# A long convolution's last inverse-transform step: from data-stationary products of 64 columns to a stationary table in two column halves, with transposes behind it

## The chip, the cores and the metric

One Trainium2 chip, 8 NeuronCores, one program on all of them. Each core has TensorE (PE), VectorE (DVE), ScalarE (ACT), GpSimd (POOL) and a DMA queue engine (SP), each with its own instruction stream, joined by semaphores. The metric is the device time in microseconds (us) of the slowest core, the median over executions.

## The reference, cut to what matters

The program is one layer of a diffusion backbone. Half of the mixed channels go through two long convolutions, one after the other, each over the whole sequence of 2048 tokens:

```python
def fft_long_conv(u, k_f, bias):
    L = u.shape[1]
    U = jnp.fft.rfft(u, n=2 * L, axis=1)
    y = jnp.fft.irfft(U * k_f[None], n=2 * L, axis=1)[:, :L]
    return y + u * bias.astype(jnp.float32)
...
    z = x1 * fft_long_conv(v, k_f[:, 0], p['hy_bias'][0])
    z = x2 * fft_long_conv(z, k_f[:, 1], p['hy_bias'][1])
```

`k_f` is the transform of a filter that a small network computes. `u` is 2048 tokens x 512 channels in float32. Around it stand an input projection, a recurrent branch, an output projection and a gated ConvFFN. Outputs are `y_prompt`, `y_sample` and the new recurrent state.

## The kernel before

The kernel runs in three parts: the input part (projections and scans), `hyena` (all long convolutions, on every core) and the tail (output projection and ConvFFN of the core's own window of tokens). The change is in `hyena`.

**Turns.** The 512 channels are four tiles of 128 (`CT = 4`), and each has two convolutions (`order` 0 and 1), so there are 8 turns. A turn writes the transform as matrix products, in these steps, each in batches that fill one PSUM bank of 128 x 512 float32 numbers: `turn_rows` (4 batches of 4 transposes), `first` (8, one product of 512 columns each, then through DRAM and back to swap axes), `second` (8, four products of 128 columns), the product with the filter on DVE and POOL, `back1` (8), `turn_pairs` (8, four transposes each) and `back2` (4). A batch is computed by PE, and ACT copies it out of PSUM into SBUF, except for `back2`: there DVE adds the biased input (`biased`), and POOL multiplies by the gate and writes `z` (`out["back2"]`). The next turn's `turn_rows` reads `z` or the next `v`.

**`back2` before** (L1353 to L1360). For batch j, each of 8 tiles of `spectrum` (128 x 128) is the stationary operand, and the table `back2_t` (128 x 64) is the moving one. `halves[order]` is 64 columns for order 0 and 12 for order 1, where only the core's own window is needed. A float32 product appears in the trace as two passes, each an LDWEIGHTS and a MATMUL, and a transpose as one.

**Interleaving.** Beside the convolution of one turn runs the filter of a later one: `taps` and `f_first` in the first half, and `f_second` (8 batches of four products of 128 columns, copied out by two ACT and two DVE instructions, with one more ACT copy in batch 0) in the second. Small batches for the context tokens (`ctx_turn`, `ctx_forward`, `ctx_back`, `ctx_taps`, `ctx_filter`) and for the conditioning vector (`ada`, `ada_turn`) are put between them. `interleave` builds one list of batches at build time, and **every engine goes through this same list in order**, doing what the batch asks of it. In the second half of a turn the list is `LAST_HALF`:

```
before: turn_pairs0 f_second0 turn_pairs1 ada3 turn_pairs2 f_second1 turn_pairs3 back2_0 f_second2
        turn_pairs4 ada_turn3 turn_pairs5 f_second3 back2_1 turn_pairs6 f_second4 turn_pairs7
        ctx_back back2_2 f_second5 back2_3 f_second6 ctx_filter f_second7
```

So ACT copies out `turn_pairs1` only after it has copied out `f_second0`. The last turn (`ONLY_CONV`) has no filter beside it.

**Banks.** Batches of `CONV_CHAIN` (40 before) take the four banks of `conv_bank` in turn: batch n waits until batch n-4 has been copied out. Filter batches take three banks of `filter_bank` in the same way.

**A product in column groups that is there already.** `ada` (L1433) and its relative of the input part (L934) use stationary operands of 32 columns and write them to four groups of 32 PSUM partitions, in the order k = 0, 1, 2, 3, 0, ... of the groups: 8 products, 16 passes.

Of the kernel before, what the change touches and what calls it, by code (L numbers as in the profile page):

```python
# [11 lines left out]
ACT = mybir.ActivationFunctionType  # L12
# [1067 lines left out]
def numbered(stage, *which):  # L1080
    return [(stage, j) for j in which]
# [3 lines left out]
              + numbered("turn_rows", 3) + numbered("first", 4, 5, 6, 7))  # L1085
CONV_MIDDLE = (numbered("second", 0, 1, 2, 3) + [x for j in range(4) for x in (("back1", j), ("second", j + 4))]
               + numbered("back1", 4, 5, 6, 7))
CONV_LAST = (numbered("turn_pairs", 0, 1, 2, 3) + numbered("back2", 0) + numbered("turn_pairs", 4, 5) + numbered("back2", 1)
             + numbered("turn_pairs", 6, 7) + numbered("back2", 2, 3))
FILTER_FIRST, FILTER_SECOND = one_ahead("taps", "f_first"), numbered("f_second", *range(8))  # L1090
CONV_CHAIN = CONV_FIRST + CONV_MIDDLE + CONV_LAST
FILTER_CHAIN = FILTER_FIRST + FILTER_SECOND
BATCHES = {"turn_rows": 4, "first": 8, "second": 8, "back1": 8, "turn_pairs": 8, "back2": 4, "taps": 8, "f_first": 8, "f_second": 8,
           "ctx_turn": 1, "ctx_forward": 1, "ctx_back": 1, "ctx_taps": 1, "ctx_filter": 1,
           "ada": LATE_PER_TURN, "ada_turn": LATE_PER_TURN}

# [38 lines left out]
def hyena(nc, sem, d, keep, finished):  # L1135


    with ExitStack() as ctx:
# [15 lines left out]
        spectrum = sb("hy_spectrum", [P, 32, P])  # L1154
        spectrum_c = sb("hy_by_channel", [P, 64, 64])
        swapped = rows[:, 8:].rearrange("p (j q) c -> p j q c", q=4)
        gated = swapped.rearrange("p j q c -> p j (q c)")

        taps = spectrum_c[:, 48:64].rearrange("p (j q h) b -> p j q (h b)", j=2, q=4)
        f_sent = sb("f_sent", [P, 4, 4, P])  # L1160
# [4 lines left out]
        back2_t, ctx_taps = sb("back2_table", [P, 64]), sb("ctx_taps", [P, 2, P])  # L1165
# [46 lines left out]
        with nc.Block() as block:  # L1212
# [79 lines left out]
            def _(pe):  # L1292
                def batch(stage, j, ct, order, turn, f_turn):
                    if (stage, j) in CONV_CHAIN:
                        at = CONV_CHAIN.index((stage, j))
                        bank = conv_bank[:, at % 4, :]
                        if at >= 4:
                            before, jb = CONV_CHAIN[at - 4]
                            pe.wait_ge(biased if before == "back2" else out[before], turn * BATCHES[before] + jb + 1)
                        elif turn:  # L1300
                            pe.wait_ge(biased, turn * 4 - 3 + at)
                    elif (stage, j) in FILTER_CHAIN:
                        at = FILTER_CHAIN.index((stage, j))
                        bank = filter_bank[:, at % 3]
                        before, jb = FILTER_CHAIN[at - 3 if at >= 3 else 21 + at]
                        if at >= 3:
                            pe.wait_ge(out[before], f_turn * 8 + (jb + 1))
                            if before == "f_second":
                                pe.wait_ge(re_ready, f_turn * 9 + (jb + 2))
                        elif turn is not None:  # L1310
                            pe.wait_ge(out[before], f_turn * 8 + (jb - 7))
                            if before == "f_second":
                                pe.wait_ge(re_ready, f_turn * 9 + (jb - 7))
# [31 lines left out]
                    elif stage == "turn_pairs":  # L1345
# [4 lines left out]
                        for q in range(4):  # L1350
                            g = 4 * j + q
                            last = pe.transpose(four(bank)[:, q], flat[:, g:4096:32], ident[:])
                    elif stage == "back2":  # L1353

                        pe.wait_ge(out["turn_pairs"], turn * 8 + 2 * j + 2)
                        if turn == 0 and j == 0:
                            pe.wait_ge(back2_loaded, 16)
                        for q in range(8):
                            last = pe.matmul(bank[:, 64 * q:64 * q + halves[order]], spectrum[:, 8 * j + q], back2_t[:, :halves[order]],
                                             start=True, stop=True)  # L1360
                    elif stage == "taps":

                        if turn is None and j == 0:
# [81 lines left out]
            def _(act):  # L1445
                def batch(stage, j, ct, order, turn, f_turn):
# [16 lines left out]
                    elif stage == "first":  # L1463
                        act.wait_ge(mm[stage], turn * 8 + j + 1)
                        if sends_before(stage, j, turn, f_turn):

                            act.wait_ge(sent_done[j % 4], sends_before(stage, j, turn, f_turn) * 16)
                        nc.scalar.activation(sent[:, j % 4].rearrange("p q c -> p (q c)"), bank,
                                             ACT.Copy).then_inc(out[stage], 1)
                    elif stage == "f_first":  # L1470
                        act.wait_ge(mm[stage], f_turn * 8 + j + 1)
                        if sends_before(stage, j, turn, f_turn):
                            act.wait_ge(f_sent_done[j % 4], sends_before(stage, j, turn, f_turn) * 16)
                        nc.scalar.activation(f_sent[:, j % 4].rearrange("p q c -> p (q c)"), filtered,
                                             ACT.Copy).then_inc(out[stage], 1)
                    elif stage == "second":
                        act.wait_ge(mm[stage], turn * 8 + j + 1)
                        if j == 0:
                            act.wait_ge(out["back2"], turn * 4 + 4)
                        if j >= 2:  # L1480
                            act.wait_ge(slots_ready, turn * 8 + j - 1)
                        to = swapped[:, j % 2].rearrange("p q c -> p (q c)")
                        nc.scalar.activation(to[0:64], bank[64:128], ACT.Copy)
                        nc.scalar.activation(to[64:128], bank[0:64], ACT.Copy).then_inc(swap_ready, 1)  # L1484
                    elif stage == "back1":
                        act.wait_ge(mm[stage], turn * 8 + j + 1)
                        nc.scalar.activation(spectrum_c[:, 8 * j:8 * j + 8, :].rearrange("p r b -> p (r b)"), bank,
                                             ACT.Copy).then_inc(out[stage], 1)
                    elif stage == "f_second":
                        act.wait_ge(mm[stage], f_turn * 8 + j + 1)  # L1490
                        to = f_re[:, 4 * j:4 * j + 4].rearrange("p q c -> p (q c)")
                        nc.scalar.activation(to[0:64], filtered[0:64], ACT.Copy)
                        last = nc.scalar.activation(to[64:128], filtered[0:64], ACT.Copy).then_inc(re_ready, 1)
                        if j == 0:
                            act.wait_ge(re_ready, f_turn * 9 + 1)
                            nc.scalar.activation(f_re[96:97, 0], filtered[96:97, 0:P], ACT.Copy).then_inc(re_ready, 1)  # L1496
                    elif stage == "turn_pairs":
                        act.wait_ge(mm[stage], turn * 8 + j + 1)
                        nc.scalar.activation(spectrum[:, 4 * j:4 * j + 4].rearrange("p q c -> p (q c)"), bank,
                                             ACT.Copy).then_inc(out[stage], 1)  # L1500
                    elif stage == "ctx_turn":
                        act.wait_ge(mm[stage], turn + 1)
                        nc.scalar.activation(ctx_rows[:], ctx_bank[:, 0, :P], ACT.Copy).then_inc(out[stage], 1)
                    elif stage == "ctx_filter":
                        act.wait_ge(mm[stage], f_turn + 1)
                        nc.scalar.activation(ctx_f[:, 0], ctx_bank[:, 0, 0:P], ACT.Copy)
                        nc.scalar.activation(ctx_f[:, 1], ctx_bank[:, 0, P:2 * P], ACT.Copy)
                        nc.scalar.activation(ctx_f[:, 2], ctx_bank[:, 0, 0:P], ACT.Copy).then_inc(ctx_copied, 1)

                        act.wait_ge(ctx_copied, f_turn * 2 + 1)  # L1510
                        nc.scalar.activation(ctx_f[0:1, 2], ctx_f[0:1, 1], ACT.Copy).then_inc(ctx_copied, 1)
                        act.wait_ge(ctx_copied, f_turn * 2 + 2)
                        nc.scalar.activation(ctx_f[0:1, 1], ctx_f[0:1, 1], ACT.Copy, scale=0.0).then_inc(out[stage], 1)
                    elif stage == "ada":
                        act.wait_ge(mm[stage], turn * LATE_PER_TURN + j + 1)
                        if j:
                            act.wait_ge(mm["ada_turn"], turn * LATE_PER_TURN + j)
                        nc.scalar.activation(ada_rows[:], ada_sums, ACT.Copy).then_inc(out[stage], 1)
                        c = LATE_PER_TURN * turn + j + 2
                        if c < LATE_TILES:  # L1520
                            nc.scalar.dma_start(wada[c % 2][:], d["w_ada_late"][c]).then_inc(ada_loaded[c % 2], 16)
# [823 lines left out]
```

## Time and profile before

| | |
|---|---|
| Time, median of 3 executions (lowest, highest) | 1564.43 us (1561.58, 1565.41) |
| Span of the profiled execution, slowest core (core 5) | 1555.9 us |
| Median time less that span | 8.5 us |
| Spans of the 8 cores | 1528.9 to 1555.9 us |
| PE busy, PE weight loads busy | 1320.3 us (85%), 1106.2 us (71%) |
| DVE, ACT, POOL busy | 935.8, 702.5, 501.3 us |

The profiled execution is not among the three that were timed. Its span runs from its first instruction to its last one, and what lies around the span is not seen in a profile; I take it as the 8.5 us between the span and the median. In the rows a time is us from the start of the span; `PE` is a matmul or a transpose, `PEld` a load of the stationary operand. `128*128 128x64` is a stationary operand of 128 x 128 and a moving one of 128 partitions x 64 columns. The duration of a PE instruction contains its way through the array, so instructions that follow closely overlap: the start of the next group tells what a group costs.

### The profile page before, as it was taken

To read this page: it belongs to the slowest core of one execution; us is meant where nothing else is said; L and a number is where in the kernel's file an instruction comes from. 1 tells how busy PE (TensorE), PEld (TensorE's weight loads), DVE (VectorE), ACT (ScalarE), POOL (GpSimd) and SP (SyncE) were. 2 spreads that over 40 slices of the span, in tenths; PEclk is the share of its full clock that TensorE was granted. 3 is DMA by queue.
4 is the path that set the end of the run, shared out by engine and by line. 5 is a ranking of instruction groups with operands and counts; after the bars stand their busy time and mean duration, and the time that the engine had idled before them with its cause. 6 is when DMAs were issued, how large, how long until landed. Compare 5 with 4: busy or idle time off the path is not lost. (4 is left out here: it accounts for less than half of the span.)

```text
span 1555.9 us, 20737 instructions; the slowest of 8 cores (1528.9 to 1555.9 us)
## 1 busy us (share of the span) xinstructions
PE 1320.3 (85%) x7908; PEld 1106.2 (71%) x7908; DVE 935.8 (60%) x1488; ACT 702.5 (45%) x1200; POOL 501.3 (32%) x311
## 2 busy tenths in 40 slices
PE   5688899899897956899899999999688778777797
PEld 2476687687685745778687787878577677677796
DVE  5685764775685744546354454535339788888802
ACT  4663343344334524657476565757443422222231
POOL 4343223233223200313122021313315635444474
PEclk8699999899898988999999999999879898988778
DMA  8520111111110198654849294673623122223341
GB/s 276 182 82 27 62 46 33 61 48 34 62 57 24 57 284 267 197 165 140 242 138 278 83 297 142 164 226 89 199 103 109 55 94 91 99 82 113 112 151 46
DMA packets 125458, 195.22 MB, mean 125 GB/s; under 512 B 16622, under 2 KB 87662, under 8 KB 121710
## 3 DMA queue, kind: packets, MB, share of 16 engines
q1 hardware_dynamic: 102608, 144.60, 31.1%
q10 hardware_dynamic: 22752, 49.29, 9.3%
q8 instruction: 64, 1.05, 0.3%
q14 instruction: 34, 0.28, 0.1%
HBM read 146.69 MB, written 46.96 MB: 124 GB/s over the span
## 5 line engine op out<-in xcount | busy, mean ns | idle before, releaser
L1780 PE MATMUL tail_banks<-tail_in_hi,tail_w_split 128*128 128x272 f32 (+1 forms) x656 | 172.7, 346 | 51.4 <-DVE ffn_hidden L2070 38.3
L1536 POOL TENSOR_TENSOR early<-early,home 128x512 f32<-128x512 f32 x64 | 86.3, 1352 | 340.9 <-ACT early L1484 340.7
L2031 DVE SCALAR_TENSOR_TENSOR ffn_hidden<-grid,tail_early,ffn_hidden 128x256 f32<-128x256 f32 x176 | 178.1, 1012 | 6.3
L1780 PEld LDWEIGHTS tail_banks<-tail_in_hi,tail_w_split 128*128 128x128 f32 x656 | 127.2, 213 | 61.0 <-DVE ffn_hidden L2070 45.1
L1935 POOL TENSOR_TENSOR tail_w_split<-tail_early,tail_w_split 128x1024 fp32r<-128x1024 f32 (+1 forms) x45 | 123.1, 2746 | 123.1 <-ACT tail_w_split L1860 123.1
L974 PE MATMUL in_banks<-xh_rest,in_w_hi 128*128 128x512 f32 (+2 forms) x384 | 137.7, 359 | 0.0
L974 PE MATMUL in_banks<-xl_rest,in_w_hi 128*128 128x512 f32 (+2 forms) x384 | 135.2, 352 | 0.0
L974 PE MATMUL in_banks<-xh_rest,in_w_lo 128*128 128x512 f32 (+2 forms) x384 | 135.2, 352 | 0.0
L443 ACT ACTIVATE padded<-in_banks 128x384 f32<-128x384 f32 (+1 forms) x80 | 34.0, 466 | 223.0 <-PE in_banks L974 89.1
L1586 DVE TENSOR_TENSOR hy_by_channel<-filter_bank,early 128x512 f32<-128x512 f32 x64 | 44.3, 692 | 132.7 <-PE filter_bank L1369 132.5
L1780 PE MATMUL tail_banks<-tail_in_lo,tail_w_split 128*128 128x272 f32 (+1 forms) x328 | 111.5, 340 | 0.0
L1369 PEld LDWEIGHTS filter_bank<-early 128*128 128x128 f32 x512 | 67.0, 199 | 42.9 <-issue 29.0
L1023 PE MATMUL in_norm_banks<-home,gate_w 128*128 128x512 f32 (+2 forms) x160 | 71.3, 599 | 29.1 <-ACT home L496 18.6
L1593 DVE COPY home<-filter_bank 64x512 f32<-64x512 f32 x64 | 44.4, 694 | 75.9 <-ACT home L1496 52.3
L1369 PE MATMUL filter_bank<-early 128*128 128x128 f32 x512 | 71.4, 285 | 21.4 <-PEq L330 13.4
L1911 ACT ACTIVATE ffn_hidden<-ffn_hidden 128x272 f32<-128x272 f32 x22 | 9.5, 431 | 170.5 <-DVE ffn_hidden L2031 170.5
L641 DVE COPY padded<-padded 128x2 f32<-128x2 f32 x28 | 14.3, 523 | 119.9 <-ACT padded L443 118.7
L1780 PE MATMUL tail_banks<-hidden_hi,tail_w_split 128*128 128x272 f32 x352 | 80.6, 325 | 6.9 <-POOL tail_w_split L1935 4.0
L1336 PE MATMUL conv_bank<-hy_spectrum,early 128*128 128x128 f32 x512 | 72.0, 290 | 12.0 <-DMA hy_spectrum<-swap_first_dram 8.1
L1336 PEld LDWEIGHTS conv_bank<-hy_spectrum,early 128*128 128x128 f32 x512 | 66.2, 202 | 21.0 <-issue 15.4
L1023 PEld LDWEIGHTS in_norm_banks<-home,gate_w 128*128 128x128 f32 x160 | 33.2, 216 | 65.9 <-ACT home L496 31.6
L1935 POOL TENSOR_TENSOR tail_w_split<-tail_w_whole,tail_w_split 128x1024 fp32r<-128x1024 f32 (+1 forms) x22 | 59.3, 2696 | 60.3 <-ACT tail_w_split L1860 60.3
(247 smaller groups left out, 3440.8 us busy)
## 6 DMA issues: line engine op xcount, KB each, us to landing
swap_f_first_dram<-f_sent ACTq DMA_DIRECT2D x64, 256.0 KB, 6.1
f_spectrum<-swap_f_first_dram SPq DMA_DIRECT2D x64, 256.0 KB, 6.1
swap_first_dram<-hy_sent ACTq DMA_DIRECT2D x64, 256.0 KB, 4.2
hy_spectrum<-swap_first_dram SPq DMA_DIRECT2D x64, 256.0 KB, 5.5
tail_early<-w_up_in SPq DMA_DIRECT2D x29, 512.0 KB, 3.3
in_w_whole<-w_in_in SPq DMA_DIRECT2D x20, 512.0 KB, 3.7
home<-x_rows_in SPq DMA_DIRECT2D x17, 512.0 KB, 6.7
pre_dram<-in_result SPq DMA_DIRECT2D x8, 1088.0 KB, 4.8
```

What stands on the lines that cost most here:

```text
L443: last = nc.scalar.activation(padded[:, to:to + width], bank[:, first:first + width], ACT.Copy)
L641: nc.vector.tensor_copy(padded[:, at - 2:at], padded[:, at + width - 2:at + width])
L974: last = pe.matmul(by_tile(out, b), weight[:, u, k], in_block(first, rest, b, k), start=(k == 0 and j == 0), stop=(k == KM - 1 and j == 2))
L1023: pe.matmul(norm_banks[:, n % 3, :w], gate_w[:, 2 * direction + gate, :], x[:, s:s + w], start=True, stop=True).then_inc(gate_mm, 1)
L1336: last = pe.matmul(four(bank)[:, q], second_t[:, g], spectrum[:, g], start=True, stop=True)
L1369: last = pe.matmul(four(bank)[:, q], hidden[:, rt * P:rt * P + P], w3[:, f_order(order, turn)], start=True, stop=True)
L1536: nc.gpsimd.tensor_tensor(swapped[:, j % 2], swapped[:, j % 2], f_im[:, 4 * j:4 * j + 4], ALU.mult).then_inc(cross_ready, 1)
L1586: nc.vector.tensor_tensor(flat4(taps[:, j % 2]), filtered, flat4(decay[:, 4 * j:4 * j + 4]), ALU.mult).then_inc(out[stage], 1)
L1593: nc.vector.tensor_copy(to[64:128], filtered[64:128])
L1780: last = pe.matmul(out, weight[:, slot, i], value(k), start=(first and i == 0 and j == 0), stop=(final and i == tiles - 1 and j == 2))
L1935: nc.gpsimd.tensor_tensor(w_lo[:, n % SPLIT_SLOTS, :tiles], w_whole[n % WHOLE_SLOTS][:, :tiles], w_hi[:, n % SPLIT_SLOTS, :tiles].bitcast( ...
L2031: last = nc.vector.scalar_tensor_tensor(out=out, in0=source, scalar=weight, in1=out, op0=ALU.mult, op1=ALU.add)
```

## The change

`back2` becomes two batches. The new `half_back` makes the table the stationary operand, 64 columns wide, and moves the data: product q = 0 writes PSUM partitions 0 to 63 (the left half of the array's columns) and q = 1 writes 64 to 127, each with 512 moving columns, four tiles of `spectrum`. ACT copies the bank into the new `half_turned` (free space in `rows`, two buffers). `back2` is then four transposes of 128 x 128 into another bank, which DVE and POOL take as before. Both orders now compute all 64 columns of the table. `CONV_CHAIN` has 44 batches, and the list becomes:

```
after:  turn_pairs0 f_second0 turn_pairs1 half_back0 ada3 turn_pairs2 f_second1 turn_pairs3 back2_0
        half_back1 f_second2 turn_pairs4 ada_turn3 turn_pairs5 f_second3 back2_1 half_back2 turn_pairs6
        f_second4 turn_pairs7 ctx_back back2_2 half_back3 f_second5 back2_3 f_second6 ctx_filter f_second7
```

```diff
-CONV_LAST = (numbered("turn_pairs", 0, 1, 2, 3) + numbered("back2", 0) + numbered("turn_pairs", 4, 5) + numbered("back2", 1)
-             + numbered("turn_pairs", 6, 7) + numbered("back2", 2, 3))
+CONV_LAST = (numbered("turn_pairs", 0, 1) + numbered("half_back", 0) + numbered("turn_pairs", 2, 3) + numbered("back2", 0)
+             + numbered("half_back", 1) + numbered("turn_pairs", 4, 5) + numbered("back2", 1) + numbered("half_back", 2)
+             + numbered("turn_pairs", 6, 7) + numbered("back2", 2) + numbered("half_back", 3) + numbered("back2", 3))
...
+        half_turned = rows[:, :8].rearrange("p (j q) c -> p j q c", q=4)
...
@@ tensor engine
-                        if at >= 4:
+                        if at >= 4 or turn:
                             before, jb = CONV_CHAIN[at - 4]
-                            pe.wait_ge(biased if before == "back2" else out[before], turn * BATCHES[before] + jb + 1)
-                        elif turn:
-                            pe.wait_ge(biased, turn * 4 - 3 + at)
+                            pe.wait_ge(biased if before == "back2" else out[before],
+                                       (turn - (at < 4)) * BATCHES[before] + jb + 1)
...
-                    elif stage == "back2":
+                    elif stage == "half_back":
 
                         pe.wait_ge(out["turn_pairs"], turn * 8 + 2 * j + 2)
                         if turn == 0 and j == 0:
                             pe.wait_ge(back2_loaded, 16)
-                        for q in range(8):
-                            last = pe.matmul(bank[:, 64 * q:64 * q + halves[order]], spectrum[:, 8 * j + q], back2_t[:, :halves[order]],
+                        for q in range(2):
+                            last = pe.matmul(four(bank)[64 * q:64 * q + 64], back2_t[:], spectrum[:, 8 * j + q:8 * j + 8:2],
                                              start=True, stop=True)
+                    elif stage == "back2":
+                        pe.wait_ge(out["half_back"], turn * 4 + j + 1)
+                        for q in range(4):
+                            last = pe.transpose(four(bank)[:, q], half_turned[:, j % 2, q], ident[:])
...
@@ scalar engine
+                    elif stage == "half_back":
+                        act.wait_ge(mm[stage], turn * 4 + j + 1)
+                        if j >= 2:
+                            act.wait_ge(mm["back2"], turn * 4 + j - 1)
+                        nc.scalar.activation(half_turned[:, j % 2].rearrange("p q c -> p (q c)"), bank,
                                              ACT.Copy).then_inc(out[stage], 1)
```

## Rows read from the trace of the kernel before

**Rows 1.** The page: span and slowest core
```profile
span 1555.9 us, 20737 instructions; the slowest of 8 cores (1528.9 to 1555.9 us)
```

**Rows 2.** Busy us of each engine in stretches, core 5; then clock and DMA share
```profile
core 5: us, PE busy (x) PEld busy (x) DVE busy (x) ACT busy (x) POOL busy (x), PEclk, DMA share, GB/s
651.30:671.50 20.20, 20.20 (x190) 19.88 (x191) 13.89 (x23) 13.38 (x27) 5.11 (x4) 1.00 0.16 57
...
718.40:738.60 20.20, 20.20 (x190) 19.88 (x191) 12.15 (x23) 13.38 (x27) 1.55 (x4) 1.00 0.08 28
...
873.50:876.90 3.40, 3.40 (x17) 3.40 (x18) 1.70 (x3) 1.18 (x2) 0.39 (x1) 0.50 0.00 0
1010.00:1016.90 6.90, 6.90 (x35) 6.90 (x35) 2.44 (x5) 2.96 (x8) 0.39 (x1) 0.51 0.01 2
...
1136.30:1146.20 9.90, 9.90 (x48) 9.82 (x47) 0.63 (x2) 1.20 (x2) 0.78 (x2) 0.50 0.00 1
```

**Rows 3.** PE in order of time, second half of turn 0: start, us, what
```profile
652.71 0.60 PE L1352 MATMUL conv_bank<-ident,hy_by_channel 128*128 128x128 f32 x4
653.24 0.64 PE L1433 MATMUL ctx_bank<-wada_late,act_c 128*32 128x128 f32 x16
653.82 0.71 PE L1352 MATMUL conv_bank<-ident,hy_by_channel 128*128 128x128 f32 x4
...
655.26 0.61 PE L1352 MATMUL conv_bank<-ident,hy_by_channel 128*128 128x128 f32 x4
655.71 1.90 PE L1359 MATMUL conv_bank<-back_table,hy_spectrum 128*128 128x64 f32 x16
657.44 1.11 PE L1381 MATMUL filter_bank<-f_spectrum,early 128*128 128x128 f32 x8
658.39 0.60 PE L1352 MATMUL conv_bank<-ident,hy_by_channel 128*128 128x128 f32 x4
...
671.51 0.72 PE L1322 MATMUL conv_bank<-ident,hy_z 128*128 128x128 f32 x5
```

**Rows 4.** ACT in the same stretch
```profile
652.91 0.59 ACT L1492 ACTIVATE home<-filter_bank 64x512 f32<-64x512 f32 x1 [0.30 <-PE filter_bank L1381]
...
654.14 0.27 ACT L1496 ACTIVATE home<-filter_bank 1x128 f32<-1x128 f32 x1
...
654.43 0.60 ACT L1499 ACTIVATE hy_spectrum<-conv_bank 128x512 f32<-128x512 f32 x1
...
659.81 1.09 ACT L1499 ACTIVATE hy_spectrum<-conv_bank 128x512 f32<-128x512 f32 x2
```

**Rows 5.** PE timeline, input part: 16 passes of 512 columns in four column groups
```profile
18.28 1.92 PE L934 MATMUL in_banks<-wada,act_c 128*32 128x512 f32 x16 [0.19 <-DMA wada<-w_ada_in]
```

**Rows 6.** PE timeline, turn 1: two batches of `first` and what follows
```profile
677.37 1.88 PE L1328 MATMUL conv_bank<-early 128*128 128x512 f32 x4
679.09 0.61 PE L1322 MATMUL conv_bank<-ident,hy_z 128*128 128x128 f32 x4
```

**Rows 7.** PE timeline, end of turn 5, fourth `back2` first
```profile
1009.15 2.62 PE L1359 MATMUL conv_bank<-back_table,hy_spectrum 128*128 128x12 f32 x16
...
1016.88 1.06 PE L1322 MATMUL conv_bank<-ident,early 128*128 128x128 f32 x8
```

**Rows 8.** PE timeline, last turn
```profile
1096.46 0.71 PE L1396 MATMUL ctx_bank<-early 128*128 128x128 f32 x4 [2.57 <-ACT early L1503]
1098.95 1.08 PE L1433 MATMUL ctx_bank<-early,act_c 128*32 128x128 f32 x16 [1.78 <-DVEq L1619]
...
1132.64 1.85 PE L1359 MATMUL conv_bank<-back_table,hy_spectrum 128*128 128x12 f32 x16
...
1135.30 2.49 PE L1359 MATMUL conv_bank<-back_table,hy_spectrum 128*128 128x12 f32 x16
1137.64 1.95 PE L1352 MATMUL conv_bank<-ident,hy_by_channel 128*128 128x128 f32 x8
1139.38 6.84 PE L1359 MATMUL conv_bank<-back_table,hy_spectrum 128*128 128x12 f32 x32
```

More of the change, by code:

```diff
@@ L1092 @@
 FILTER_CHAIN = FILTER_FIRST + FILTER_SECOND
-BATCHES = {"turn_rows": 4, "first": 8, "second": 8, "back1": 8, "turn_pairs": 8, "back2": 4, "taps": 8, "f_first": 8, "f_second": 8,
+BATCHES = {"turn_rows": 4, "first": 8, "second": 8, "back1": 8, "turn_pairs": 8, "half_back": 4, "back2": 4, "taps": 8, "f_first": 8, "f_second": 8,
            "ctx_turn": 1, "ctx_forward": 1, "ctx_back": 1, "ctx_taps": 1, "ctx_filter": 1,
@@ L1499, in batch @@
                         nc.scalar.activation(spectrum[:, 4 * j:4 * j + 4].rearrange("p q c -> p (q c)"), bank,
+                                             ACT.Copy).then_inc(out[stage], 1)
+                    elif stage == "half_back":
[3 more added lines that the diff above has]
+                        nc.scalar.activation(half_turned[:, j % 2].rearrange("p q c -> p (q c)"), bank,
                                              ACT.Copy).then_inc(out[stage], 1)
```

## The prediction

> **What bounds the kernel now.** I first read the page for the span, 1555.9 us on core 5 [rows 1]; 1564.43 - 1555.9 leaves 8.5 us around it, which I hold fixed, so every change of the span is added to the median. Next come the busy times by stretch. In the second half of a turn, 651.3 to 671.5, PE is busy for all 20.20 of 20.2 us at a clock of 1.00 (2.4 GHz), ACT for 13.38 us, and turn 1 has the same 20.20 of 20.2 us [rows 2]. PE's instruction stream sets the length of this stretch, and the next turn begins behind it, at 671.51 [rows 3]. Every core goes through all 8 turns, so what one turn gains or loses counts 7 times, and the last turn, which has no filter work beside it, is costed by itself. Last I read PE and ACT in order of time, to see how far ACT lags behind PE.
>
> **What is taken away.** One `back2` batch is 16 passes. It starts at 655.71, and the next group starts at 657.44: 1.73 us, 0.108 per pass (its duration of 1.90 has 0.17 more, the last pass's way through the array), though its moving operand has only 64 columns [rows 3]. The following group of 8 passes takes 0.95 where 8 passes without `back2` ahead of them take 0.89 (its 1.06 less the 0.17 of the array's way), so I count 1.79 us. With 12 columns in place of 64 a batch costs about the same (duration 1.85 against 1.90) [rows 3, 8]. Per turn 4 x 1.79 = 7.2 us of PE go.
>
> **What is added on PE.** `half_back` has 2 products, 4 passes, of 512 columns. Two batches of `first` with four passes of 512 columns go from 677.37 to 679.09, 0.43 each [rows 6]. One after the other, 4 x 0.43 = 1.72 us, as much as the old batch. But 16 passes of 512 columns in four column groups take 1.92 us with the array's way, 1.75 without, where one after the other they would take 6.9 [rows 5]: four groups run at once. Two groups are the same thing, so I take 0.86 us. The bounds are 0.86 and 1.72, with 1.29 if only the inner two passes overlap. I take the low end, as the row has the same column count and the same kind of product.
>
> Going from full-width products to column groups and back costs something. The 16 passes of `ada` go from 653.24 to 653.82, 0.58 us, where four at a time need 4 x 0.108 = 0.43 [rows 3]; `turn_pairs1` ahead of it takes 0.53 against 0.45 of another such batch (655.26 to 655.71). So I add 0.10 behind each `half_back`; ahead of it PE stands anyway (below). The Trainium skill, TensorEngine Tiling, Key Properties, says that a change of the tiling mode drains TensorE. By that rule, with a drain of the 0.17 us that a pass needs beyond its issue, the eight changes would cost 1.4 us per turn; the sum goes by the rows, 0.4.
>
> The new `back2` is four transposes: 0.45 us (655.26 to 655.71) [rows 3]. A batch is then 0.86 + 0.10 + 0.45 = 1.41 us against 1.79: PE is relieved of 0.38 us, **1.5 us per turn**.
>
> **What is added on ACT, and the waits.** Each `half_back` needs an ACT copy of 128 x 512: 0.60 us, or 0.49 behind another one (two in 1.09) [rows 4]. That is 2.4 us more per turn on an engine with 13.38 of 20.2 us busy, so ACT has room in sum. What counts is the order. `half_back0` stands directly behind `turn_pairs1`, whose copy it needs, and ACT takes `f_second0` first. The handover from PE to ACT is about 0.04 us behind the modelled end of a group; from ACT back to PE I assume 0.12 (at 0.05 or 0.2 the sum would shift by 0.3 us per turn). I walk through turn 0 with these.
>
> - `half_back0`: PE has issued `turn_pairs1` by 652.71 + 0.45 = 653.16. ACT copies `f_second0` from 652.91, its third copy stands at 654.14, and `turn_pairs1` is copied from 654.43 to 655.03 [rows 4]. `half_back0` starts at 655.15: PE stands for **1.99 us**. Before, `ada3`, `turn_pairs2`, `f_second1` and `turn_pairs3` filled this time, with `back2_0` as the first batch that needed the copies. All of them are now queued behind the waiting instruction.
> - `half_back1` needs the copy of `turn_pairs3`. PE: `half_back0` to 656.11, `ada3` 0.58, `turn_pairs2` 0.55, `f_second1` 0.89, `turn_pairs3` 0.45, `back2_0` 0.45, ready at 659.03. ACT: `turn_pairs2` ends on PE at 657.41 and is copied to 658.05; `f_second1` ends at 658.3 and is copied (two of 0.59) to 659.53; `turn_pairs3` to 660.15. Start 660.27: **1.24 us**.
> - `half_back2` needs `turn_pairs5`: PE is ready at 664.56 (0.96 + 0.89 + 0.45 + 0.14 + 0.51 + 0.89 + 0.45 later), ACT has the copy at 664.64, start 664.76: **0.20 us**.
> - `half_back3` needs `turn_pairs7`: PE ready at 668.41, ACT ends `f_second4` at 668.46 and the copy at 669.1, start 669.22: **0.81 us**.
> - Behind it `back2_3` finds its copy done behind `f_second5`; four more groups put the next turn's `turn_rows` at 674.19 in place of 671.51.
>
> Waits of 4.24 us less 1.52 us of relief: **+2.7 us per turn**, which is also 674.19 - 671.51. DVE's and POOL's part of `back2` keeps its size. `z` is late by about 2 us with the batch itself, and its reader `turn_rows` is late by more. The banks bind nowhere: each batch four places back has been copied by then. The transfers of the next turn's `first` start behind `first` and move with it. Bounds: 2.0, if the copies follow one another in 0.49 throughout, and 5.9, the same walk with 1.72 us per `half_back`. Seven turns: 7 x 2.7 = **+18.9 us**.
>
> **The last turn.** At 2.4 GHz the same walk gives: wait 1.0 at `half_back0`, 0.5 at each of the next two, and at the end `turn_pairs7` copied, `half_back3`, its copy, `back2_3`; the last `back2` ends some 2.5 us sooner than before. But before, the clock is 0.50 (1.2 GHz) from 1136.3 to 1146.2 [rows 2]: `back2_1` takes 2.34 to the next group, the two `turn_pairs` 1.74, the last two `back2` 6.84 [rows 8]. At 1.2 GHz the new batches end about 1 us later than before. I take -1 us, bounds -2.5 and +1.
>
> **The clock.** In turns 3 and 5 of core 5 the clock falls at the fourth `back2`, for 3.4 us from 873.5 and 6.9 us from 1010.0 [rows 2]; both are turns with 12 moving columns. From that `back2` to the next turn 7.73 us pass [rows 7] where the durations above give 1.79 + 3 x 0.89 = 4.46: 3.3 us lost there, by length 1.7 in turn 3, 5.0 together. In turn 0 with 64 columns it did not fall [rows 2]. The change puts 512 columns in place of 12, so I expect most of this back: **-3.5 us**, bounds 0 and -5.
>
> **Sum:** +18.9 - 1 - 3.5 = +14.4, 1564.4 + 14.4 = **1579 us**. The likeliest case's own range: 7 x 2.0 - 2.5 - 5 = +6.5 to 7 x 3.2 + 1 = +23, 1571 to 1587 (0.5 per turn for the unknown of the changes of mode).
>
> **Rivals.** A difference within 0.3%, 4.7 us, is what a measurement of this kernel cannot tell from none.
>
> - *The column halves do not overlap, or only in part.* For it: in `ada` all groups have their passes spread over eight products, here each group has one product, and its two passes come in succession. Against it: [rows 5]. Fully serial: 7 x 5.9, with the last turn at +2.4 and -3.5: +40, 1604 us; in part (1.29): 7 x 4.3 + 0.7 - 3.5 = +27, 1592 us. Chance 0.12.
> - *The clock falls in the waits.* PE will idle 4.2 of 23 us, mostly in the first half of the stretch. The clock fell before 1098.95, behind idle times of 2.57 and 1.78 us [rows 8]. If it falls for 6.9 us in each of 8 turns, 3.3 us each: +26 above the sum with nothing of the 3.5 got back, 1609 us. The Trainium skill, TensorE: Matmul & The Clock Gate, Part 4, says that transposes do not count as work for the clock gate; by it the new batches have fewer counting passes. The trace speaks against the strong form, as `turn_pairs` ran at a clock of 1.00 among products [rows 2, 3]. Chance 0.07.
> - *Faster: the clock decides.* The columns keep the clock up in the last turn (-2.5 there, and the tail starts at 2.4 GHz) and in turns 3 and 5 (-5), while ACT runs closer behind PE than I walk, so that the waits are 2 us per turn in place of 4.2: 7 x 0.5 - 7.5 = -4, and -6 with the start of the tail, 1558 us. It decides once the waits are under 1.9 us per turn. Against it: the wait of 1.99 us at `half_back0` alone is fixed by ACT's order. Chance 0.07.
> - *No change that can be told:* the walk's sizes at their low ends together, about +3, 1567 us. Chance 0.08.
>
> The forecast has 0.66. With the no-change case taken in, and the serial case's nearer part, the range is 1562 to 1600. Faster 0.07, same 0.09, slower 0.84.
>
> **What the profile after would show.** Right: `half_back` with 4 passes of 592 ns that start in pairs and a busy time near 1.03 us per batch; idle time of PE ahead of its first batch near 2 us, released by ACT's copy of `turn_pairs1`, and 1.2, 0.2, 0.8 us ahead of the others; PE busy under 20 of 23 us in each second half; the distance from one turn's first `turn_rows` to the next one's longer by 2.7 us; ACT with 32 more copies of 0.6 us; a clock of 1.00 at the ends of turns 3 and 5. Wrong: batches of 1.9 us (serial), a clock of 0.5 behind the first wait (second rival), or waits that sum to under 2 us per turn.

## The result and the profile after

The changed kernel is slower: ratio of its time to that of the kernel before 1.0181 (95% interval 1.0123 to 1.0238); medians 1591.9 and 1565.4 us. Measured again, it was 1596.7 against 1574.3 us, ratio 1.0136 (1.0094 to 1.0177), that is +21 us (+15 to +28). Runs in which one half of the chip was disturbed are left out of medians and ratios. The forecast was 1579 us, +14.4, with a range of 1562 to 1600. The ratios put the kernel at 1593 and 1586 us (1564.4 times each), inside that range; the likeliest case's own range, 1571 to 1587, holds only the second.

The profile's slowest core is now core 7:

```profile
span 1605.9 us, 20305 instructions; the slowest of 8 cores (1563.6 to 1605.9 us)
...
PE 1353.6 (84%) x7652; PEld 1101.9 (69%) x7652; DVE 934.9 (58%) x1488; ACT 724.5 (45%) x1232; POOL 503.6 (31%) x311
```

Part of the longer span lies ahead of the change. In the mean of the eight cores the first `turn_pairs` starts at 658.2 us in place of 646.6, and the code ahead of it is the same. In the experiments below it starts at 659 with the changed code and at 657 with the old one on one chip, and at 650 with the changed code on another. So most of the difference goes with the chip and the run, and I compare stretches of turns, and core 5 with core 5.

The second half of a turn, and the last turn, core 5, busy times by engine:

```profile
core 5: us, PE busy (x) PEld busy (x) DVE busy (x) ACT busy (x) POOL busy (x), PEclk, DMA share, GB/s
659.13:682.52 23.39, 19.73 (x158) 15.50 (x159) 13.11 (x22) 16.11 (x31) 4.47 (x4) 1.00 0.12 38
728.67:752.11 23.44, 19.74 (x158) 15.51 (x159) 11.80 (x23) 16.11 (x31) 1.56 (x4) 1.00 0.08 28
1158.59:1172.40 13.81, 11.08 (x68) 6.80 (x68) 1.58 (x5) 6.74 (x12) 1.17 (x3) 1.00 0.00 1
```

The second halves take 23.4 us in place of 20.2 [rows 2], in all turns that no other event lengthens, and PE is busy for only 19.7 of them. PE in order of time in turn 0:

```profile
659.13 0.69 PE L1353 MATMUL conv_bank<-ident,hy_by_channel 128*128 128x128 f32 x4 [0.78 <-ACT hy_by_channel L1492]
...
660.54 0.60 PE L1353 MATMUL conv_bank<-ident,hy_by_channel 128*128 128x128 f32 x4
662.96 1.08 PE L1360 MATMUL conv_bank<-hy_spectrum,back_table 128*64 128x512 f32 x4 [1.81 <-issue]
663.97 0.65 PE L1438 MATMUL ctx_bank<-wada_late,act_c 128*32 128x128 f32 x16
664.54 0.71 PE L1353 MATMUL conv_bank<-ident,hy_by_channel 128*128 128x128 f32 x4
...
666.43 0.60 PE L1365 MATMUL conv_bank<-ident,early 128*128 128x128 f32 x4
668.14 1.08 PE L1360 MATMUL conv_bank<-hy_spectrum,back_table 128*64 128x512 f32 x4 [1.11 <-ACT hy_spectrum L1504]
...
672.13 0.60 PE L1365 MATMUL conv_bank<-ident,early 128*128 128x128 f32 x4
672.79 1.08 PE L1360 MATMUL conv_bank<-hy_spectrum,back_table 128*64 128x512 f32 x4
...
676.13 0.60 PE L1365 MATMUL conv_bank<-ident,early 128*128 128x128 f32 x4
677.40 1.08 PE L1360 MATMUL conv_bank<-hy_spectrum,back_table 128*64 128x512 f32 x4 [0.67 <-ACT hy_spectrum L1504]
...
682.52 1.06 PE L1323 MATMUL conv_bank<-ident,hy_z 128*128 128x128 f32 x8
```

And ACT at the first wait, the third copy of `f_second0`, then that of `turn_pairs1`:

```profile
660.74 0.59 ACT L1497 ACTIVATE home<-filter_bank 64x512 f32<-64x512 f32 x1 [0.30 <-PE filter_bank L1386]
...
661.97 0.27 ACT L1501 ACTIVATE home<-filter_bank 1x128 f32<-1x128 f32 x1
662.26 0.60 ACT L1504 ACTIVATE hy_spectrum<-conv_bank 128x512 f32<-128x512 f32 x1
```

Set beside [rows 3]: `back2` with 16 passes is gone, `half_back` (L1360) takes 1.01 us to the next group, and the transposes (L1365) are short. PE has issued `turn_pairs1` at 660.99 (660.54 + 0.45) and starts `half_back0` at 662.96, 1.97 us later; ACT ends the copy it needs at 662.86. Ahead of the others PE stands for 1.26, 0.21 and 0.82 us (668.14, 672.79, 677.40, each less 0.45 and the start of the `back2` before it). The profile names no releaser for the first wait of turn 0 (`issue`); that it is ACT's copy rests on the 0.10 us between the copy's end and the start. For 24 other waits on core 5, in all eight turns, it names the copy:

```profile
PE conv_bank L1360 <- ACT hy_spectrum L1504: 25.6, 24, 1.9
```

In a few turns the clock fell behind the first of these waits, with no transfer waited for. Core 3, turn 1:

```profile
736.38 1.08 PE L1360 MATMUL conv_bank<-hy_spectrum,back_table 128*64 128x512 f32 x4 [1.85 <-ACT hy_spectrum L1504]
737.39 1.03 PE L1438 MATMUL ctx_bank<-wada_late,act_c 128*32 128x128 f32 x16
738.36 1.12 PE L1353 MATMUL conv_bank<-ident,hy_by_channel 128*128 128x128 f32 x4
739.27 1.84 PE L1386 MATMUL filter_bank<-f_spectrum,early 128*128 128x128 f32 x8
740.95 0.61 PE L1353 MATMUL conv_bank<-ident,hy_by_channel 128*128 128x128 f32 x4
```

The eight passes from 739.27 take 1.68 us in place of 0.89: the granted clock was 0.50 from 737.5 to 740.8, and this second half takes 24.98 us in place of 23.45. It happened in 7 of the 56 second halves of this profile.

### The profile page after: what moved, and what is told of

It reads as the page before. It is cut to its first block and busy times, and to the rows that moved or that the text cites. A ratio compares the mean times of both kernels' runs of the same rounds, so it can differ in the third digit from the quotient of the medians.

```text
span 1605.9 us, 20305 instructions; the slowest of 8 cores (1563.6 to 1605.9 us)
## 1 busy us (share of the span) xinstructions
PE 1353.6 (84%) x7652; PEld 1101.9 (69%) x7652; DVE 934.9 (58%) x1488; ACT 724.5 (45%) x1232; POOL 503.6 (31%) x311
## 5 line engine op out<-in xcount | busy, mean ns | idle before, releaser
L1791 PE MATMUL tail_banks<-tail_in_hi,tail_w_split 128*128 128x272 f32 (+1 forms) x656 | 178.6, 356 | 45.9 <-DVE ffn_hidden L2081 35.5
L1791 PEld LDWEIGHTS tail_banks<-tail_in_hi,tail_w_split 128*128 128x128 f32 x656 | 132.9, 224 | 55.2 <-DVE ffn_hidden L2081 42.5
L974 PE MATMUL in_banks<-xh_rest,in_w_hi 128*128 128x512 f32 (+2 forms) x384 | 146.4, 381 | 0.0
L974 PE MATMUL in_banks<-xl_rest,in_w_hi 128*128 128x512 f32 (+2 forms) x384 | 143.5, 374 | 0.0
L974 PE MATMUL in_banks<-xh_rest,in_w_lo 128*128 128x512 f32 (+2 forms) x384 | 143.5, 374 | 0.0
L1023 PE MATMUL in_norm_banks<-home,gate_w 128*128 128x512 f32 (+2 forms) x160 | 76.8, 639 | 19.1 <-ACT home L496 12.4
L974 PEld LDWEIGHTS in_banks<-xh_rest,in_w_hi 128*128 128x128 f32 x384 | 80.2, 209 | 8.7
L974 PEld LDWEIGHTS in_banks<-xl_rest,in_w_hi 128*128 128x128 f32 x384 | 80.2, 209 | 8.6
L974 PEld LDWEIGHTS in_banks<-xh_rest,in_w_lo 128*128 128x128 f32 x384 | 80.1, 209 | 8.6
L138 POOL TENSOR_TENSOR in_w_hi<-in_w_whole,zero 128x1024 fp32r<-128x1024 f32 x20 | 45.3, 2265 | 126.0 <-PE in_banks L974 88.2
L1337 PE MATMUL conv_bank<-hy_spectrum,early 128*128 128x128 f32 x512 | 71.0, 287 | 15.8 <-DMA hy_spectrum<-swap_first_dram 11.5
```

The lines of the kernel that those rows point to most:

```text
L138: nc.gpsimd.tensor_tensor(wb["hi"][:, u], wb["whole"][:], wb["zero"], ALU.add).then_inc(wb["hi_ready"], 1)
L974: last = pe.matmul(by_tile(out, b), weight[:, u, k], in_block(first, rest, b, k), start=(k == 0 and j == 0), stop=(k == KM - 1 and j == 2))
L1023: pe.matmul(norm_banks[:, n % 3, :w], gate_w[:, 2 * direction + gate, :], x[:, s:s + w], start=True, stop=True).then_inc(gate_mm, 1)
L1337: last = pe.matmul(four(bank)[:, q], second_t[:, g], spectrum[:, g], start=True, stop=True)
L1791: last = pe.matmul(out, weight[:, slot, i], value(k), start=(first and i == 0 and j == 0), stop=(final and i == tiles - 1 and j == 2))
```

## The experiments

**The changed kernel again.**

> The changed kernel once more, beside the kernel before on one chip, for the size of the loss. If the loss sits in the seven second halves of the turns (+3.2 us each, measured as 23.4 against 20.2 us) and the last turn gives 1.9 us back, the ratio is near 1.013 (+20 to +22 us). If the input part, which was 11.6 us longer in the mean of the cores in the first profile of the changed kernel, is longer because of the change too, the ratio is 1.02 and the first turn_pairs again starts some 10 us later than before.

Measured: 1.0136 (1.0094 to 1.0177), +21 us; undisturbed second halves 23.4 us on all cores, last turn 13.8 on six cores and 16.7 on two. The loss is that of the stretches; the start of the first `turn_pairs` (659.0 in the mean) is 2 us later than with the old code on the same chip (657.0, in the run with 64 columns below), not some 10. The clock fell behind the first wait, without a transfer, in 5 of the 56 second halves.

**Another order of the same batches** (the list in short form).

```diff
-CONV_LAST = turn_pairs 0 1, half_back 0, turn_pairs 2 3, back2 0, half_back 1, turn_pairs 4 5,
-            back2 1, half_back 2, turn_pairs 6 7, back2 2, half_back 3, back2 3
+CONV_LAST = turn_pairs 0 1 2 3, half_back 0, turn_pairs 4 5, half_back 1, back2 0, turn_pairs 6 7,
+            half_back 2, back2 1, half_back 3, back2 2 3
```

> The changed kernel with another order of the same batches: turn_pairs 0 to 3, half_back 0, turn_pairs 4 5, half_back 1, back2 0, turn_pairs 6 7, half_back 2, back2 1, half_back 3, back2 2 3, so that two or more batches of PE stand between a copy by ScalarE and the batch that needs it. Theory of the waits: the 4.2 us in which PE stands go almost wholly, the second half of a turn takes 19.0 to 20.0 us (23.4 now, 20.2 before), and the kernel is some 5 us faster than the one before. Rival, the batches themselves cost more (the changes between full width and column groups, ScalarE's 2.4 us more per turn as the new bound): 21.5 us or more per second half, still slower than before by 7 us or more.

Measured: ratio 0.9946 (0.9914 to 0.9978), faster than before. A second half takes 19.59 us; core 0, PE:

```profile
661.30 0.68 PE L1353 MATMUL conv_bank<-ident,hy_by_channel 128*128 128x128 f32 x4 [0.78 <-ACT hy_by_channel L1492]
...
664.82 1.06 PE L1386 MATMUL filter_bank<-f_spectrum,early 128*128 128x128 f32 x8
665.81 1.08 PE L1360 MATMUL conv_bank<-hy_spectrum,back_table 128*64 128x512 f32 x4
666.82 1.16 PE L1353 MATMUL conv_bank<-ident,hy_by_channel 128*128 128x128 f32 x8
667.82 1.06 PE L1386 MATMUL filter_bank<-f_spectrum,early 128*128 128x128 f32 x8
...
680.89 1.06 PE L1323 MATMUL conv_bank<-ident,hy_z 128*128 128x128 f32 x8
```

There is no bracket with idle time left, so the waits cost 23.4 - 19.6 = 3.8 us per turn, and they were the loss. On the same chip this order took 1565.1 us where the changed kernel took 1596.7 (medians): of these 31.6 us the seven second halves give 27 and the last turn 3 (14.6 to 11.5 in the mean of the cores). The same rows give the batches' own price: the group ahead of `half_back` takes 0.99 (664.82 to 665.81) in place of 0.89, `half_back` 1.01, and the two `turn_pairs` batches behind it 1.00 in place of 0.89. With `back2`'s 0.45, PE saves 20.21 - 19.59 = 0.62 us per turn where I had counted 1.5. Seven turns of it are 4.3 us. Of the 8.5 us gained on the kernel before (3.5 to 13.5) this is the smaller part: 64 columns in place of 12 gain 7.4 by themselves, as the run with 64 columns below shows.

**The copies on VectorE.**

```diff
-                    elif stage == "half_back":   # scalar engine
-                        nc.scalar.activation(half_turned[:, j % 2]..., bank, ACT.Copy).then_inc(out[stage], 1)
+                    elif stage == "half_back":   # vector engine
+                        nc.vector.tensor_copy(half_turned[:, j % 2]..., bank).then_inc(out[stage], 1)
```

> As the reordered one, but VectorE makes the copies of half_back, so ScalarE has the same work as before. If ScalarE's sum is what bounds the reordered second half, this one takes 18.9 to 19.3 us per second half and is 3 us or more faster than the reordered one; if PE's own instructions bound it, both are alike within 0.3 us per turn; if VectorE lags (it has 13.9 of 20.2 us busy in turns of order 0 and a copy costs 0.69 us), it is slower in the turns of order 0 alone.

Measured: 0.9967 (0.9939 to 0.9996). The second halves of order 1 take 19.6 us as with ACT's copies, so ACT's sum does not bound them; those of order 0 take 20.9, where one transpose batch waits for DVE (core 1):

```profile
683.70 0.63 PE L1365 MATMUL conv_bank<-ident,early 128*128 128x128 f32 x4 [1.09 <-DVE early L1579]
```

**The kernel before with 64 moving columns in both orders.**

```diff
-    pe.matmul(bank[:, 64 * q:64 * q + halves[order]], spectrum[:, 8 * j + q], back2_t[:, :halves[order]], ...)
+    pe.matmul(bank[:, 64 * q:64 * q + 64], spectrum[:, 8 * j + q], back2_t[:], ...)
```

> The kernel before, with one edit: in turns of order 1 back2 moves 64 columns in place of 12 (12 are used). A batch costs the same time on PE at full clock. Theory that the few moving columns let the clock fall: no fall at the ends of turns 1, 3 and 5, and in the last turn the clock stays at 2.4 GHz, so that it takes 11.5 us in place of 15.7, and the kernel is 5 to 8 us faster than before. Rival, the gaps and transposes of the last turn let it fall, or the falls at the ends of the turns come at random: the last turn stays at 15 to 16 us, the time is the same within 0.3%.

Measured: 0.9953 (0.9928 to 0.9978), faster, with more columns computed. The last turn takes 11.3 us on all eight cores in place of 15.1 to 16.2; core 5, PE:

```profile
1138.92 1.90 PE L1359 MATMUL conv_bank<-back_table,hy_spectrum 128*128 128x64 f32 x16
...
1141.59 1.90 PE L1359 MATMUL conv_bank<-back_table,hy_spectrum 128*128 128x64 f32 x16
1143.32 1.09 PE L1352 MATMUL conv_bank<-ident,hy_by_channel 128*128 128x128 f32 x8
1144.25 3.68 PE L1359 MATMUL conv_bank<-back_table,hy_spectrum 128*128 128x64 f32 x32
```

`back2` is 1.73 us to the next group throughout, where [rows 8] have 2.34 and the last two together 6.84 (3.68 here). The second halves of turns 1, 3 and 5 together are longer than three undisturbed ones by 0.1 us in the mean of the cores; in the kernel before it was 3.6, and the clock had fallen at the end of 12 of these 24 stretches, here of none. So the 12 columns let the clock fall. With the change the excess is 0.8 (1.4 when run again), none of it at the fourth `back2`.

**One product of full width.**

```diff
-    for q in range(2):
-        last = pe.matmul(four(bank)[64 * q:64 * q + 64], back2_t[:], spectrum[:, 8 * j + q:8 * j + 8:2], ...)
+    last = pe.matmul(bank, ident[:], spectrum[:, 8 * j:8 * j + 8:2], ...)
```

> The reordered kernel with another product in half_back: one product, 2 passes of 512 columns, with the full 128 x 128 identity as the stationary operand, on the even one of each pair of tiles (the odd tiles and the table are left out of the computation). PE has the same 0.86 us of columns per batch, but never leaves its full width. Theory, the changes between full width and column groups cost 0.33 us per batch (1.64 measured per half_back and back2 together, against 0.86 + 0.45): a second half of a turn takes 18.3 us in place of 19.6. Rival, the 0.33 us are ScalarE's pace or the longer operand's own cost: it stays at 19.3 us or more.

Measured, in one execution: 18.3 us per second half. Core 0, PE, the group ahead, the product, the groups behind:

```profile
657.41 1.06 PE L1385 MATMUL filter_bank<-f_spectrum,early 128*128 128x128 f32 x8
658.30 1.02 PE L1359 MATMUL conv_bank<-hy_spectrum,ident 128*128 128x512 f32 x2
659.16 1.06 PE L1353 MATMUL conv_bank<-ident,hy_by_channel 128*128 128x128 f32 x8
660.06 1.06 PE L1385 MATMUL filter_bank<-f_spectrum,early 128*128 128x128 f32 x8
```

0.89, 0.86 and 0.90 us for the stretches that were 0.99, 1.01 and 1.00. The step into the column groups and out again costs 0.33 us per batch, 1.3 per turn (19.59 - 18.25 for four). This run also changes the stationary operand's width and the number of products; the next one and the last keep both and show the same cost at the edges.

**Both products in the same half.**

```diff
-        pe.matmul(four(bank)[64 * q:64 * q + 64], ...)
+        pe.matmul(four(bank)[0:64], ...)
```

> The reordered kernel with both products of half_back written to the left column half, PSUM partitions 0 to 63, and only these copied (the right half's results are left out). Theory, the two halves run at once in the changed kernel: here the four passes follow one another, a batch takes 1.72 us and more, and a second half takes 22.5 to 23.1 us in place of 19.6. Rival, the passes were one behind the other before already: 19.6 us as before.

Measured, in one execution: 23.0 us per second half. Core 0, PE:

```profile
643.39 1.06 PE L1386 MATMUL filter_bank<-f_spectrum,early 128*128 128x128 f32 x8
644.37 1.93 PE L1360 MATMUL conv_bank<-hy_spectrum,back_table 128*64 128x512 f32 x4
646.24 1.17 PE L1353 MATMUL conv_bank<-ident,hy_by_channel 128*128 128x128 f32 x8
647.24 1.06 PE L1386 MATMUL filter_bank<-f_spectrum,early 128*128 128x128 f32 x8
```

1.87 us for the four passes in place of 1.01, 0.86 more, which is two passes of 0.43: the halves overlap fully in the changed kernel. With one half alone the batch still has 0.15 us beyond its four passes (1.72), and the groups around it keep 0.98 (ahead, 643.39 to 644.37) and 1.00 us.

**`f_second0` behind `half_back0`.**

```diff
+LAST_HALF.remove(("f_second", 0))
+LAST_HALF.insert(LAST_HALF.index(("half_back", 0)) + 1, ("f_second", 0))
```

> The changed kernel with one batch moved: f_second 0 behind half_back 0 in place of ahead of turn_pairs 1, so that ScalarE copies turn_pairs 1 at once. Theory, each wait is the distance to ScalarE's copy in list order, walked with the measured durations: the first wait falls from 1.97 to 1.0 us, the second grows from 1.26 to 1.5 us as ScalarE's copies of f_second 0 now stand there, and a second half takes 22.7 us in place of 23.4. If only the first wait mattered, 22.4 us. Rival, the wait comes from entering the column groups and not from the copy: 1.97 us stay, 23.4 us.

Measured, in one execution: 22.6 us in turn 0 and 22.7 in the others. Core 0, PE, turn 0:

```profile
643.53 1.14 PE L1355 MATMUL conv_bank<-ident,hy_by_channel 128*128 128x128 f32 x8 [0.78 <-ACT hy_by_channel L1494]
645.44 1.08 PE L1362 MATMUL conv_bank<-hy_spectrum,back_table 128*64 128x512 f32 x4 [0.77 <-issue]
646.45 1.16 PE L1388 MATMUL filter_bank<-f_spectrum,early 128*128 128x128 f32 x8
647.53 0.65 PE L1440 MATMUL ctx_bank<-wada_late,act_c 128*32 128x128 f32 x16
...
650.00 0.60 PE L1367 MATMUL conv_bank<-ident,early 128*128 128x128 f32 x4
651.77 1.08 PE L1362 MATMUL conv_bank<-hy_spectrum,back_table 128*64 128x512 f32 x4 [1.18 <-ACT hy_spectrum L1506]
...
666.16 1.06 PE L1325 MATMUL conv_bank<-ident,hy_z 128*128 128x128 f32 x8
```

`half_back0` comes 1.91 us behind the first `turn_pairs` (3.83 before the move), a wait of 0.94 us (the eight transposes ahead are issued in 0.97) in place of 1.97: the wait follows ACT's copy, and the rival, 1.97 us as before, falls. The second wait is 1.32 (651.77 less 650.45), almost the 1.26 it was, where 1.5 had been walked. That the total came out as walked is in part luck: `f_second0` now stands between `half_back0` and `ada` and takes 1.08 us in place of 0.89, since PE leaves the column groups and enters them once more, a term that the walk left out. -1.03 + 0.06 + 0.19 = -0.78 us, against 23.39 - 22.63 = 0.76. The clock fell in none of these 56 second halves.

**Two `half_back` batches behind each other.**

```diff
+CONV_LAST = turn_pairs 0 1 2 3 4, half_back 0 1, turn_pairs 5 6, back2 0 1, turn_pairs 7,
+            half_back 2 3, back2 2 3
+(half_back 1 and 3 are kept directly behind 0 and 2 in LAST_HALF)
```

> The reordered kernel with the half_back batches put two and two behind each other (0 1 and 2 3), so PE goes into column groups four times less per turn in entries and exits together. If each entry and exit pair costs 0.33 us, a second half takes 18.9 us in place of 19.6, the last turn stays near 11 us, and the kernel is 4 to 5 us faster than the reordered one, a ratio near 0.991 to the one before. If the waits come back, since the copies of two batches are wanted close together, it takes 19.6 us or more and is not faster than the reordered one.

Measured: ratio 0.9896 (0.9843 to 0.9950), 19.0 us per second half, last turn 10.5 us on seven cores. It is faster than the kernel before, and its second halves are the shortest of the versions that compute everything; its ratio's interval overlaps with that of the reordered kernel, which ran on another chip. Core 0, PE:

```profile
655.13 0.68 PE L1355 MATMUL conv_bank<-ident,hy_by_channel 128*128 128x128 f32 x4 [0.78 <-ACT hy_by_channel L1494]
...
660.08 1.94 PE L1362 MATMUL conv_bank<-hy_spectrum,back_table 128*64 128x512 f32 x8
661.95 1.16 PE L1388 MATMUL filter_bank<-f_spectrum,early 128*128 128x128 f32 x8
...
674.10 1.06 PE L1325 MATMUL conv_bank<-ident,hy_z 128*128 128x128 f32 x8
```

Two batches take 1.87 us together where two single ones took 2.02, and the groups around them pay once.

## Why the prediction was right, and which terms were off

- **The waits.** This was the main step, and it held in turn 0: walked 1.99, 1.24, 0.20 and 0.81 us, measured 1.97, 1.26, 0.21 and 0.82. The reordered kernel shows that they are the loss, and the moved `f_second0` that they follow ACT's order.
- **The halves overlap.** Right: 1.01 us per batch; with the same half, 1.87. The serial rival falls.
- **The change of mode.** This is the step that failed by size. I took 0.10 us behind each `half_back`, 0.4 per turn. It is 0.10 ahead of it, 0.15 in it and 0.10 behind, by rounded rows; 0.33 by the whole stretch, 1.3 per turn. The rows had it: `ada` takes 0.58 us where its passes need 0.43, and `turn_pairs1` ahead of it 0.53 in place of 0.45 [rows 3]. I named both and applied only the 0.10 behind, as `turn_pairs2` has it. Here what lies ahead of a batch hides in the wait, and `half_back0` shares its visit with `ada`, so about 0.8 shows where I had 0.4: a turn grew by 3.2 us, not 2.7, and seven by 22.6 (3.18 and 6 x 3.23) against 18.9.
  The Trainium skill says that a change of tiling mode drains TensorE (TensorEngine Tiling, Key Properties). Priced with the 0.17 us of a pass's way through the array, an estimate, that gave 1.4 us per turn. The 1.3 us of the reordered kernel agree in size; that a drain is what takes the time is not shown.
- **The last turn.** Forecast -1 us, measured -1.9 on six cores of eight and -1.1 in the mean (15.7 to 14.6). On the other two the clock had fallen to 0.50 before this stretch and stayed there for its first 7 us. That the mean meets the forecast is in part luck: core by core it was -1.6 to -2.3 us, and +1.1 and +1.7 on those two.
- **The clock in the odd turns.** Forecast -3.5 us; the mean of the cores went from 3.6 to 0.8 (1.4 when run again), -2.8 and -2.2. Right in kind: the falls at the fourth `back2` are gone. The rival of the clock falling in the waits came in part. The clock was 1.00 in most second halves, with transposes and waits in them, but it fell behind the first wait in 7 of 56 (5 of 56 when run again), at 1.3 to 1.6 us each, about 1.3 and 0.9 us in the mean of the cores. Four of the 7 are in turns 1 and 3 and are most of the 0.8. The prediction had named a clock of 0.5 there as a sign of being wrong.
- **The sum.** 22.6 - 1.1 - 2.8 = +18.7 us of stretches. In the first profile the even turns are also 3.0 us longer than before beyond this. In three of them the clock fell behind the first wait; in the others PE waits for a transfer, and where the wait is long the clock falls behind it, as in turn 2 of core 6:

```profile
813.58 2.05 PE L1386 MATMUL filter_bank<-f_spectrum,early 128*128 128x128 f32 x8 [7.24 <-DMA f_spectrum<-swap_f_first_dram]
```

The kernel before, the one with 64 columns and the reordered one have 2.6, 4.2 and 3.8 us of this, the changed one 5.6 and 3.4; whether the change adds to the waits for transfers is open. The sum of the second run, 22.6 - 1.1 - 2.2 + 0.8 = +20.1, is close to the time measured with it, +21 us (+15 to +28). The first ratio gives +28 (+19 to +37); that its excess lies in the longer input part is not shown.

## What to carry to other kernels

When every engine goes through one list, cost a new batch by where its input's copy stands in the copying engine's order, not by its own length: here the same batches were 1.4% slower or 1.0% faster than the kernel before, by order alone. But not all of the 1.0% is the new product's: the old kernel with 64 columns had a ratio of 0.9953 and the reordered one 0.9946, on one chip and with overlapping intervals. With its batches in pairs the swap takes 19.0 us per second half against 20.2, but even there the two intervals touch (0.9843 to 0.9950 against 0.9928 to 0.9978). Put products that use column halves next to each other, since each visit cost 0.33 us here. Check a product that moves few columns for the clock: computing 64 columns in place of 12 made the old kernel 0.5% faster.

## What the runs showed of the hardware

- A float32 pass with 64 moving columns costs 0.108 us at a clock of 2.4 GHz, one with 12 costs 0.107 (16 in 1.71 us), so here the moving columns do not set it. With 12 the clock fell to 1.2 GHz in the last turn of every core; with 64, in the last turn of none.
- Behind a PE idle time of 1.8 to 1.9 us the clock fell to 1.2 GHz in 7 and in 5 of 56 second halves, about 1.5 us lost each; with the wait at 0.94 us, in none of 56.
- Two products of two passes each in the two column halves take 1.01 us at 512 columns, 1.87 in one half, though each product's two passes stand next to each other in the program.
- From full width to 64-column halves and back costs 0.33 us in float32, at 512 moving columns; two batches in one visit pay it once.
